# New tokens' values on four column groups, early gate projections, and a reordered last stage in a hybrid decoder layer

## What was changed

The new tokens' values are computed with the probabilities as the stationary operand and the values as the moving one, head h on column group h, into rows 0, 32, 64 and 96 of a bank. VectorE copies the four rows into a zeroed tile, one f32 transpose in the next turn of the chunk loop turns them, and VectorE writes the result. Four gate projections of the branch stage (token blocks 0 and 1) move into the last turns of the chunk loop, through `gbank`, and their sigmoids move with them: those of block 0 in the last turn, after the normalisation of chunk 14, those of block 1 behind the normalisation of chunk 15. The first fold of the branch weights moves into the second last turn. In the last stage the embedding halves go ahead of the gate halves, both on fixed banks, and the down projection of tile 1 goes ahead of the transposes of tile 0.

```diff
     def pe_new_values(b):
-        bi = gbank(("smv", b), ("smv", b))
+        bi = gbank(("smv", b), ("nv", b))
...
-        for h in range(4):
-            for g in range(3):
+        for g in range(3):
+            for h in range(4):
                 c = 16 * g + 4 * b + h
-                ins = T.matmul(ps[:, bi, h:h + 1], lhsT=(smk[0], smk[1], smq[1])[g][:, 128 * h:128 * (h + 1)], rhs=pT_s[:, c:c + 1],
-                               start=(g == 0), stop=(g == 2))
+                ins = T.matmul(ps[32 * h:32 * h + 1, bi, 0:128], lhsT=pT_s[:, c:c + 1],
+                               rhs=(smk[0], smk[1], smq[1])[g][:, 128 * h:128 * (h + 1)], start=(g == 0), stop=(g == 2),
+                               tile_position=(0, 32 * h), skip_group_check=True)
         ins.then_inc(*pe_mix("smvp", b))
+
+    def pe_new_back(b):
+        bi = gbank(("nvt", b), ("smv", b))
+        pe.wait_ge(*at("nv", b))
+        T.transpose(out=ps[:, bi, 0:128], in_=nvs, identity=identf).then_inc(*pe_mix("nvt", b))
+
+    def pe_gate(f, bi, j):
+        t0, w = NBLK[bi]
+        key = ("br", f, bi, j)
+        b = gbank(key, (("s1", "s2")[j], f, bi))
+        pe.wait_ge(*at("t1", f, j))
+        wv = t1v[f % 3][j]
+        gemm(ps[:, b, 0:w], [(wv[:, k, :], hT[:, k, t0:t0 + w]) for k in range(8)]).then_inc(*pe_gemm(*key))
...
             if n is not None:
                 pe_ret_gemm(n, 3)
+            else:
+                pe_gate(0, 1, 0)
...
                 pe_ret_update(c, i)
+            if n is None:
+                pe_gate(0, 1, 1)
...
             if m is not None:
                 pe_ret_gemm(m, 0)
+            elif i == NCH - 2:
+                pe_gate(0, 0, 0)
...
             if m is not None:
                 pe_ret_gemm(m, 1)
+            elif i == NCH - 2:
+                pe_gate(0, 0, 1)
+            if 1 <= i < 5:
+                pe_new_back(i - 1)
             if 0 <= i < 4:
                 pe_new_values(i)
...
-                for j in range(4):
+                for j in range(2 if f == 0 and bi < 2 else 0, 4):
                     b = e8 % 8
                     e8 += 1
...
         for t in range(18):
+            if t == 1:
+                last_down(1)
...
                 for hf in range(2):
-                    b = ng % 4
-                    claim(b, ("sg", u, hf))
-                    bank_of["pg", u, hf] = b
-                    pe.wait_ge(*at("x2T", u))
-                    gemm(ps[0:rows, b, :], [(xTv[:, k, 0:rows], wpg[hf][:, k, :]) for k in range(8)]).then_inc(*pe_fin("pgp", u, hf))
-                    b = (ng + 1) % 4
-                    ng += 2
+                    b = 2 * hf + 1
                     claim(b, ("gm", u, hf))
...
+                for hf in range(2):
+                    b = 2 * hf
+                    claim(b, ("sg", u, hf))
+                    bank_of["pg", u, hf] = b
+                    pe.wait_ge(*at("x2T", u))
+                    gemm(ps[0:rows, b, :], [(xTv[:, k, 0:rows], wpg[hf][:, k, :]) for k in range(8)]).then_inc(*pe_fin("pgp", u, hf))
...
             if p is not None:
                 act_ret_apply(p, i - 1)
+            if i == NCH - 1:
+                act_sigmoids(0, 0)
...
         act_ret_apply(15, NCH - 1)
+        act_sigmoids(0, 1)
         for f in range(8):
...
+            if i == NCH - 2:
+                fold(0)
             if c is not None:
                 dve_ret_stats(c, i)
...
+            if 1 <= i < 5:
+                dve.wait_ge(*at("nvt", i - 1))
+                V.tensor_copy(out=attT[:, :, 2047 + i:2048 + i], in_=ps[:, bank_of["nvt", i - 1], 0:128:32].unsqueeze(2)).then_inc(
+                    *dve_smp("smv", i - 1))
             if 0 <= i < 4:
                 dve.wait_ge(*at("smvp", i))
-                V.tensor_copy(out=attT[:, :, 2048 + i:2049 + i], in_=ps[:, bank_of["smv", i], 0:4].unsqueeze(2)).then_inc(*dve_smp("smv", i))
+                dve.wait_ge(*at("nv0"))
+                for h in range(4):
+                    ins = V.tensor_copy(out=nvs[32 * h:32 * h + 1, :], in_=ps[32 * h:32 * h + 1, bank_of["smv", i], 0:128])
+                ins.then_inc(*dve_smp("nv", i))
```

More of the change, by code:

```diff
@@ L485, in build_once @@
     mask = view("mk_sb", OW + 12288, 1024, F32).rearrange("p (e a n) -> p e a n", e=2, a=4)
+    nvs = view("nvs", OWA + 11648, 128, F32)
     kt = view("kt", OWA + 8192, 864, F32)
@@ L1050, in pe_program, with last_down @@
         ng = 0
+        turn["d"] = 0
+        def last_down(t):
+            for q in (2, 16) if t == 2 else (t,) if t < 16 else ():
+                for hf in range(2) if q < 16 else (1,):
+                    pe_down(7, q, hf, 4 + turn["d"] % 3)
+                    turn["d"] += 1
         for t in range(18):
+            if t == 1:
+                last_down(1)
             if t >= 1:
@@ L1059, in pe_program @@
                 ins.then_inc(*pe_fin("tr3", t - 1))
[L1060 to L1063, removed]
+            if t != 1:
+                last_down(t)
             if t >= 1:
@@ L1269, in act_program @@
         act_ret_apply(15, NCH - 1)
+        act_sigmoids(0, 1)
         for f in range(8):
             for bi, (t0, w) in enumerate(NBLK):
[L1272 to L1279, removed]
+                if f or bi >= 2:
+                    act_sigmoids(f, bi)
                 if f == 0 and bi == 3:
@@ L1328, in act_program @@
                 if t >= 4:
-                    act.wait_ge(*at("plp", t - 4, 1))
+                    act.wait_ge(*at("pgp", t - 4, 1))
                 A.copy(out=x2T[(t - 1) % 3].rearrange("p (k c) -> p k c", k=8)[:, :, 0:rows],
@@ L1350, in act_program, with act_sigmoids @@
         squared(16)
+    def act_sigmoids(f, bi):
+        w = NBLK[bi][1]
+        for j in range(2):
+            n = 2 * (5 * f + bi) + j
+            act.wait_ge(*at("br", f, bi, j))
+            if n >= 4:
+                q = n // 2 - 2
+                act.wait_ge(*at(("m1", "m2")[j], q // 5, q % 5))
+            A.activation(out=sg[n % 4][:, 0:w], in_=ps[:, bank_of["br", f, bi, j], 0:w],
+                         func=AF.Sigmoid).then_inc(*act_up(("s1", "s2")[j], f, bi))
     def act_ret_v(c, i, j):
@@ L1604, in dve_program, with fold @@
         V.memset(S32, 0.0).then_inc(*dve_mix("S0"))
+        dve.wait_ge(*at("g", *qk_item(79)))
+        V.memset(nvs, 0.0).then_inc(*dve_smp("nv0"))
+        def fold(f):
+            dve.wait_ge(*at("rb", f))
+            dve.wait_ge(*at("gc"))
+            if f >= 3:
+                dve.wait_ge(*at("br", f - 3, 4, 2))
+            V.tensor_tensor(out=t1v[f % 3][2], in0=rbv[f % 2], in1=gcol.unsqueeze(2).broadcast_to([128, 8, 128]),
+                            op=ALU.mult).then_inc(*dve_ev("fold", f))
         for i in range(-1, NCH):
```

## The program it belongs to

```
mixed = (jax.nn.sigmoid(gr.astype(f32)) * (ret_out.astype(x.dtype) @ w_rb).astype(f32)
         + jax.nn.sigmoid(ga.astype(f32)) * (att_out.astype(x.dtype) @ w_ab).astype(f32))
x = x + mixed.astype(x.dtype) @ w_o
u = rms_norm(x, ln2) @ w_u
x = x + jnp.square(jax.nn.relu(u)) @ w_d
x = x + jax.nn.sigmoid(x @ w_pg) * (ple.astype(x.dtype) @ w_pl)
...
# new (sample) tokens' attention, one query each
p = jnp.exp(s - m)
o = jnp.einsum('bthj,btjhe->bthe', p, vg) / den
```

## Where the time went without the edit

| what | value |
|---|---|
| time, median of three | 1507.59 us |
| profiled execution, its own time | 1509.13 us |
| its span, slowest core (core 6) | 1508.1 us |
| TensorE busy, share of the span | 1407.2 us, 93% |
| VectorE, ScalarE, GpSimd busy | 55%, 40%, 18% |
| share of PE in the chain that ended last | 83% |
| PE busy from 674 to 685 us (end of retention, core 6) | 4.59 of 11.00 us |
| 8 bf16 products of 411 columns in the branch stage | 1.55 us |
| load of a function table on ScalarE before its first sigmoid | 1.28 us |

### One profiled run, no edit

The page is one execution under the profiler, slowest core; times in us unless marked ns, Lnnn a source line. Parts: engine busy times, 40 slices in busy tenths (PEclk is TensorE's granted clock), DMA queues, the critical chain, the costliest instruction groups (busy, mean ns, idle before and its releaser), DMA issues.

```text
span 1508.1 us, 26676 instructions; the slowest of 8 cores (1495.5 to 1508.1 us)
## 1 busy us (share of the span) xinstructions
PE 1407.2 (93%) x8968; PEld 763.2 (51%) x9079; DVE 829.4 (55%) x1601; ACT 596.7 (40%) x1317; POOL 277.8 (18%) x339
## 2 busy tenths in 40 slices
PE   5999979899789989989999989999999999999996
PEld 3445645566555544445555545554454454454443
DVE  2224437677754565554434336546656656656776
ACT  4555335566345556664222224431121121121564
POOL 2111214254213345442000001100000000000111
PEclk9999999999789999999999999999999999999999
DMA  9542262331652125006321044659999999980112
GB/s 217 142 98 93 92 132 44 70 70 38 130 117 67 45 69 115 25 25 153 70 51 29 1 103 134 105 94 167 157 158 168 176 167 151 176 162 16 71 70 85
DMA packets 51532, 152.72 MB, mean 101 GB/s; under 512 B 5692, under 2 KB 27161, under 8 KB 46280
## 3 DMA queue, kind: packets, MB, share of 16 engines
q0 software_dynamic: 8352, 43.52, 19.4%
q10 hardware_dynamic: 1540, 44.00, 14.7%
q1 hardware_dynamic: 41508, 63.49, 14.4%
HBM read 173.67 MB, written 64.81 MB: 158 GB/s over the span
## 4 chain that ended last, share of the span: by engine, by line
PE 83%; DVE 4%; DMA 4%; issue 4%; ACT 3%; POOL 1%; SPq 1%; DVEq 0%; ACTq 0%; POOLq 0%
PE psum L286 74%; DMA xu<-x 2%; DMA smk<-ks 1%; PE psum L708 1%; PE psum L651 1%; DMA xr<-x 1%; ACT x2T L1330 1%; PE psum L677 1%; PE psum L849 1%; DMA kp<-kvst 1%; PE psum L742 1%; PE psum L293 1%; PE psum L782 1%; ACT jk L1320 1%; PE psum L824 0%
## 5 line engine op out<-in xcount | busy, mean ns | idle before, releaser
L286 PE MATMUL psum<-h2T,wm 128*128 128x411 bf16 (+1 forms) x1280 | 224.3, 337 | 1.1 <-ACT h2T L1286 1.1
L286 PE MATMUL psum<-wm,rT 128*128 128x512 bf16 x996 | 222.9, 381 | 1.5
L1309 ACT ACTIVATE rl<-psum 128x411 f32<-128x411 f32 (+1 forms) x160 | 81.9, 512 | 309.9 <-PE psum L286 309.8
L1719 DVE TENSOR_TENSOR xb<-psum,xb 128x512 f32<-128x512 f32 x256 | 175.0, 690 | 40.8 <-DVE xb L1719 27.1
L286 PE MATMUL psum<-wr,hT 128*128 128x512 bf16 x738 | 179.3, 389 | 3.3 <-issue 1.3
L286 PEld LDWEIGHTS psum<-h2T,wm 128*128 128x128 bf16 x1280 | 123.9, 97 | 99.7 <-issue 2.5
L1728 DVE TENSOR_TENSOR rT<-psum,rl 128x411 bf16<-128x411 f32 (+1 forms) x160 | 93.7, 586 | 125.6 <-ACT rl L1309 125.6
L286 PEld LDWEIGHTS psum<-wm,rT 128*128 128x128 bf16 x1024 | 99.8, 98 | 117.4 <-issue 1.6
L286 PE MATMUL psum<-hT,wqk 128*128 128x512 bf16 x610 | 148.8, 385 | 3.4 <-ACT q1T L1119 1.6
L286 PE MATMUL psum<-hT,t1w 128*128 128x411 bf16 (+1 forms) x640 | 119.1, 339 | 0.0
L286 PEld LDWEIGHTS psum<-wr,hT 128*128 128x128 bf16 x768 | 72.8, 101 | 79.6 <-issue 8.7
(11 more groups left out here) (234 smaller groups left out, 1991.5 us busy)
## 6 DMA issues: line engine op xcount, KB each, us to landing
ks<-ck ACTq DMA_DIRECT2D x16, 1023.5 KB, 38.7
vs<-cv ACTq DMA_DIRECT2D x16, 1023.5 KB, 30.0
wm<-w_up POOLq DMA_DIRECT2D x8, 1024.0 KB, 45.2
wm<-w_dn POOLq DMA_DIRECT2D x8, 1024.0 KB, 35.1
y<-xb SPq DMA_DIRECT2D x16, 512.0 KB, 2.6
kt<-rk SPq DMA_DIRECT2D x17, 432.0 KB, 3.5
xr<-x SPq DMA_DIRECT2D x14, 512.0 KB, 3.9
wr<-w_ret POOLq DMA_DIRECT2D x6, 1024.0 KB, 11.1
```

Of the source, the lines that this page charges most:

```text
L286: ins = T.matmul(out, lhsT=l, rhs=r, start=(i == 0), stop=(i == n - 1))
L1309: A.activation(out=rl[nu % 4][:, 0:w], in_=ps[:, nu % 4, 0:w], func=AF.Relu).then_inc(*act_up("rl", j, fi, bi))
L1719: V.tensor_tensor(out=xv, in0=ps[0:rows, bank_of["dn", j, t, hf], :], in1=xv, op=ALU.add).then_inc(*dve_dn("dadd", j, t, hf))
```

## A guess before measuring

PE was taken to set the time where the change acts; values -4, gates +5 and last stage -6 us sum to -5 us, 1502.5 us, between 1497.5 and 1507.5 us.

## Measured

The kernel needs nearly the same time, 0.35% less.

| what | before | after |
|---|---|---|
| time, median over the runs of the comparison | 1506.78 us | 1501.90 us |
| ratio after to before | | 0.9965, 95% interval 0.9949 to 0.9982 |
| profiled span, slowest core | 1508.1 us (core 6) | 1500.5 us (core 0) |
| TensorE (PE) busy, slowest core | 1407.2 us | 1404.2 us |
| share of DVE in the chain that ended last | 4% | 5% |

The change made the kernel 0.35% faster, about 5 us. That is the sum of three larger terms of both signs. In the profiled executions the cores start their first value product anywhere between 448 and 460 us before and between 447 and 456 us after, ahead of every edit, so spans of single cores say little; stretches between fixed pieces of work say much more.

The account below looks back on a forecast made before the run.

Parts of the forecast that it names:

- New values: New tokens' values: 1.5 us a token saved, 6 us in all, less waits for a fourth bank: -4 us.
- Gates: End of chunk loop, branch stage: four projections (5.5 us) fill idle PE, but their banks wait for late sigmoids: +5 us.
- the start of the branch stage: Branch stage after the chunk loop: starts near 695 instead of 684.5 us, with 5.5 us less to do.
- The first fold: First fold of the branch weights, moved into the chunk loop: caused no wait before, so nothing comes from it.
- Last stage: Last stage: embedding halves cover waits for x2T, tile 1's down projection 1.7 us of the x2b wait: -6 us.
- the short wait: Last stage, waits for x2T (6.2 us with the long ones): embedding halves, 0.86 us, cover the short ones wholly.
- the long wait for x2b at tile 0: Last stage, one wait of 2.7 us: tile 1's down projection covers 1.7 us of it.
- The strongest way to the other side: Idle PE around 690 us lowers the clock, bank waits eat the values' gain: 1510 us; chance of slower 0.07.
- The table load: ScalarE, ahead of a block 0 sigmoid that the second gate of block 1 waits for: a load of 1.28 us.

## Looking back

### Why the prediction was right, and where its terms were off

The kernel became faster by 5 us mainly because its last stage no longer waits: with that part alone on the kernel before, the ratio was 0.9948 (1499.9 us), and with that part alone taken out of the changed kernel the ratio rose from 0.9965 to 1.0045. The moved gates took most of it back: with them undone the changed kernel took 1493.4 us, ratio 0.9905. The forecast of 1502.5 us met the measured 1501.9 us, but as a sum of terms, of which two were too small by about 2 us each, with opposite signs, and a third had the right size for another reason than was given. That the total came so close is luck.

- **New values, forecast -4 us.** The step said: 2.6 us a token become about 0.8 plus 0.25 us, 6 us in all, and a fourth bank in a rotation of three costs some 2 us of it. The products were sized well: 0.87 us for twelve, 0.27 us for the transpose. The total too: 3.6 us less (86.4 to 82.8 us on every core, and back to 86.4 us with this part undone). The step between them failed. The waits for banks were 4.8 us, not 2, and left under 1 us. About 3 us came from the clock, which the forecast did not have. In the old form seven products of 512 columns took 2.68 and 3.05 us (1.67 us at full speed) right behind the third and fourth token's values, at a mean granted clock of 0.90 and 0.89 in those turns, with PE busy for 99% of them; in the new form it is 1.00. With the old form put back into the changed kernel the slow products returned, twice on each of the eight cores, so the old form brings them. That it is the one-column products in it, and not another part of it, is inferred from the place right behind them; no run changed them without changing the bank claims and the waits too. The Trainium skill's page "TensorEngine Tiling (Array Packing)", section "Performance Considerations", advises to swap the operands and use column groups when the moving side is 64 columns or fewer (four groups at 32), and states that a product with one moving column has the latency of one with sixty. This case agrees that the swap pays for the products themselves, 2.60 us against 0.87 us. The page also warns that the copy out of PSUM may then become the bottleneck. Here PE did wait about 1 us a token for a bank, but for one that VectorE's rotary products still held, not for the copy of the values.
- **Gates, forecast +5 us.** The step said: the four gates fill idle time of PE, but they hold banks until their sigmoids, those of block 1 stand behind the normalisation of chunk 15, and the branch stage starts with such a bank. That is what happened, with a wait of 9.46 us for the sigmoid; with the two sigmoids ahead of that normalisation the wait was 2.9 us and the kernel 5.9 us shorter. The size was off: the stretch grew by 7.2 us (8.3 us up to the start of the output projection), and undoing the part gave 9 us. The mis-sized term is the start of the branch stage and what PE does after it. Counted from the first state product of the new tokens (core 6 in both), the output of chunk 15 began 5.8 us later, not 4: 133.05 us before (679.77 - 546.72) and 138.86 us after (676.07 - 537.21). The products of the branch stage began 12.4 us later, not 10.5. The forecast let the moved products run at full speed. The trace shows the fourth gate with 2.74 us behind its wait (full speed 1.56 us, granted clock 0.54) and the next groups with 2.91 and 1.19 us (1.56 and 0.86 us, granted clock 0.50). That is 1.2 us ahead of the start of the branch stage and 1.7 us behind it. And from its start to the output projection the stage took 4.2 us less than before (196.8 to 192.6 us), where the forecast had 5.5 us less: the 1.3 us between are about what the slow products add (1.7 us, less 1.0 us that the kernel before lost to slow products at the same place) and a new wait of 0.8 us for VectorE.
- **The first fold, forecast to bring nothing.** No run moved it alone. In the kernel with all of the gate part undone, the fold included, no wait for it shows, and its stretch is as long as before. That agrees.
- **Last stage, forecast -6 us.** The step said: 3 us of short waits and part of the long ones go, and tile 1's down projection fills 1.7 us. Measured: -2.9 us up to tile 1, -5.5 us over 15 tiles, +0.2 us at the end, 8.2 us. Two terms were mis-sized. The first is the short wait. Its row shows 0.23 us a tile, but the period fell from 6.87 to 6.49 us, by 0.38 us. In an unbroken series the next product is listed 0.15 us or more ahead of the listed end of the one before (1426.76 + 1.03 = 1427.79, next at 1427.62); a wait breaks this overlap too. With only the order of the halves undone the 15 tiles took 103.5 us again. The second is the long wait for x2b at tile 0. The forecast let tile 1's down projection fill 1.7 us of it; the stretch gave 2.9 us, of which 1.2 us is idle time. The other 1.7 us is the clock: on five of eight cores of the kernel before eight products behind that wait took 3.33 instead of 1.89 us at a granted clock of 0.50, and in the changed kernel it fell there on no core. With the down projection left early and the halves put back, the stretch took 433.6 us against 433.9 us on the cores of the kernel before that stayed at full clock, so the down projection fills 0.3 us by itself, and the order of the halves 0.9 us.
- **The strongest way to the other side.** The forecast named a lower clock after the idle time and bank waits that eat the gain of the values. Both happened: about 3 us of slow products around the moved gates, and bank waits of 4.8 us at the values. The sign did not turn, since the last stage gave 8.2 us and the clock stayed up at the values.
- **The table load.** The forecast counted 1.28 us for the switch to sigmoid, and that stood in the way of the fourth gate's bank. The Trainium skill's page "ScalarE: Activation LUTs", section "What ACT_TABLE_LOAD costs", gives about 1283 ns for the load and about 1380 ns more for a drain. The load agrees (1.28 us). The second part does not show in this trace: with the sigmoids earlier, the normalisation began at 666.60 and took 3.18 us, the load ran from 669.80 for 1.28 us, and the first sigmoid started at 671.09 us. Here the measurement decides.

What stays open: ratios of whole kernels put the last stage at 8 us on the kernel before and at 12 us when it is taken out of the changed one. The stretches give 8.2 us both times, and the two differ by about as much as the intervals allow. In the profiled executions the slowest core began its first value product 3.8 us later with the last stage taken out than in the changed kernel, ahead of every edit; no run tells whether that is chance. Open is also why a clock falls on some cores and not on others behind the same wait.

### What to carry to other kernels

Work moved into another engine's idle time brings its buffers along: follow each bank it holds to the reader that releases it, and to where that reader stands in its own engine's program. Here four gates filled 6 us of idle time and brought 12 us of new waits for sigmoids that stood behind a normalisation, and swapping two lines took back most of the loss. Look at the granted clock also where the engine is never idle. In a steady loop, put work that needs nothing new directly ahead of work that waits for a short copy; a wait of 0.23 us in the rows was worth 0.38 us a tile. And measure the parts of a combined change one by one: without its gate part this one would have been worth 0.95%, not 0.35%.

### What the runs showed of the hardware that was not expected

The granted clock of PE fell while PE was busy for 99% of the time. In the old form, behind twelve f32 products with one moving column and a 128x128 weight load each, the following products of 512 columns ran slowly behind two of the four such groups, on all eight cores (on core 6 seven in 2.68 and 3.05 us, 1.67 us otherwise). With four column groups and 128 moving columns this was gone on all eight, and with the old form put back it returned on all eight.

Waits of little more than a microsecond on PE were followed by products at half speed: with the order of the halves put back, waits of 0.56 and 1.25 us within three microseconds, then eight products of 512 columns in 3.32 us instead of 1.89 us. Six other cores of the same kernel had the same waits and did not slow down there. In the kernel before, five of eight cores took 435.6 us up to the second tile's transposes and three took 433.9 us, all behind a wait of 2.72 us. So the price of a wait changes from core to core by 1.7 us, and a kernel that takes the time of its slowest core tends to pay it.

Twelve f32 products of 128 columns over four column groups took 0.87 us with all 128 rows contracted, 0.07 us each. An f32 transpose of 128x128 beside them took 0.27 us.
